# Dots that read their second operand by turns from SBUF and from PSUM, with rings of ten and nine rows

## The chip, the cores and the metric

The kernel runs on one core of a Trainium2 chip. The metric is the device time in microseconds (us) of one execution. Engines are named as the profile does: PE is TensorE, DVE is VectorE, ACT is ScalarE, POOL is GpSimd, SP is SyncE.

## What is computed

A two-layer encoder over 512 positions of width 1024. Each layer has a mixer (state space, gated MLP and sparse attention side by side) and then a PEER retrieval: for each token, 8 heads pick 16 of 16,384 experts, so 128 rows of `peer_u` and 128 rows of `peer_v`, each of 1024 f32, belong to one token. The change touches only the retrieval:

```python
def block_fn(args):                      # 128 tokens
    hx, e, g = args                      # (128,1024), (128,128), (128,128)
    act = jax.nn.gelu(jnp.einsum('tkd,td->tk', peer_u[e], hx))
    return jnp.einsum('tk,tkd->td', g * act, peer_v[e])
```

`hx` is h2, the normalised and modulated input of the retrieval. The `k`-th dot of a block is `peer_u[e[:, k]] . hx` for all 128 tokens at once.

## The kernel before

The 512 positions are four blocks of 128 tokens, one token per partition, and two layers make eight (layer, block) pairs. The program runs in ten legs, g = 0 to 9. In leg g the mixers of pair g run, and beside them, woven into the same engine queues, the U part (dots) of the retrieval of pair g-1, and the V part (weighted sum): the second half of pair g-2's sum, then the first half of pair g-1's. Legs 1 to 7 have both mixers and retrieval; leg 8 has no mixers left, so dots and sums alone; leg 9 is the rest of the last sum. By the profile the dots of legs 1 to 8 begin at 237, 623, 1051, 1475, 1934, 2354, 2788 and 3222 us, and the last dot ends at 3566 us.

**U part.** POOL issues one indirect DMA (a gather, line 294) per `k`: 128 rows of 4 KB, one per partition, into a slot of `ringU`, ten slots. VectorE waits for the landing and multiplies the slot with h2 and sums along the row (line 1033, one instruction and a readout of the accumulator), 128 times a leg. A slot's next gather waits on the semaphore `dots`. h2 is held in PSUM, `h2p`, two banks wide; it is written once a leg, at the leg's end, from `hh` in SBUF (line 1572), because `hh` is reused by the next leg's mixers. Which dots run between which mixer stages on VectorE is written out by hand (`DOTS`, `DOTS_FIRST`, `gathered(n)`).

**V part.** POOL issues gathers of `peer_v` (line 305) into `ringV`, ten slots. TensorE takes four rows at a time (`mix`, line 629): a step waits until its four rows have landed and then issues 16 matmuls of 512 columns into `py`, and each row's second matmul raises the semaphore `mixed`, on which the slot's next gather waits. The steps are placed by hand as well (`MIX`, `MIX_FIRST`).

**Order on POOL.** One queue carries both kinds: per turn of its loop four U gathers, each behind its `dots` wait, then four V gathers, each behind its `mixed` wait. `NU` and `NV` are the slot counts. At the end of a leg POOL issues the first `NV` V gathers of the next leg, then waits for the routing (`routed`) and issues the first `NU` U gathers. In the tail (leg 9) both rings serve V rows (`tail_row`), so `NU + NV` slots.

**Other traffic.** SP loads 2 MB weight tiles into `wring`, on the same 16 DMA engines. The indices of a gather (`idx_g`, `idx_w`, `idxP`) lie in SBUF.

Of the kernel before, what the change touches and what calls it, by code (L numbers as in the profile page):

```python
# [27 lines left out]
D = 1024  # L28
# [12 lines left out]
NEXP = NKEY * NKEY  # L41
PAR_W, RAW_W = 2820, 288
NC = 4 * 16 + 12 * 4
NU, NV = 10, 10
NSTEP = T // 4
HS, HE = NSTEP // 2, HK // 2
NWM = 4
# [58 lines left out]
def build(nc, A, out):  # L106
    ctx = ExitStack()
    with ctx:
        def sb(name, cols, dt=F32, rows=128):
            return ctx.enter_context(nc.sbuf_tensor(name, [rows, cols], dt))  # L110

        def ps(name, cols):
            return ctx.enter_context(nc.psum_tensor(name, [128, cols], F32))
# [12 lines left out]
        hh, hT = sb("hh", D), sb("hT", D)  # L126
# [32 lines left out]
        py = ps("py", D)  # L159
        pj = [ps("pj0", 512), ps("pj1", 512)]  # L160
        pw = ps("pw", 2 * 512)
        h2p = ps("h2p", D)
        x_mid = nc.dram_tensor("x_mid", [SEQ, D], F32, kind="Internal").ap()
        g_rows = nc.dram_tensor("g_rows", [24, 128], F32, kind="Internal").ap()
        ux = A["peer_u"].rearrange("l e d -> (l e) d")
# [62 lines left out]
        def up_row(n, k):  # L228

            at = HK * (n - 1) + k  # L230
            return ringU[at % NU], landU[at % NU], 16 * (at // NU + 1)
# [764 lines left out]
        def _(v):  # L996
# [10 lines left out]
            def leg(l, b, mixers, u, v_, g):  # L1007
# [9 lines left out]
                def note(ins):  # L1017

                    chained[0] += 1
                    ins.then_inc(S["chain"], 1)  # L1020
# [4 lines left out]
                def gathered(n):  # L1025

                    if u is None:
                        return
                    while done[0] < n:
                        k = done[0]  # L1030
                        buf, land, count = up_row(g, k)
                        v.wait_ge(land, count)
                        v.tensor_tensor_reduce(out=buf[:, :], in0=buf[:, :], in1=h2p[:, :],  # L1033
                                               scale=1.0, scalar=0.0, op0=ALU.mult, op1=ALU.add,
                                               accum_out=acts[:, k:k + 1]).then_inc(S["dots"], 1)
                        done[0] += 1
# [70 lines left out]
                def discretised():  # L1107
# [10 lines left out]
                    else:  # L1118
                        v.wait_ge(S["params"], 16)
                    gathered(dots_by(b, "prepared", 0))  # L1120
                    gathered(dots_by(b, "prepared", 1))
                    are, aim, ldt = (raw[:, 256 + 8 * i:264 + 8 * i] for i in range(3))
                    dt, lre, mag = sm8(3), sm8(4), sm8(5)
# [3 lines left out]
                    link(v.tensor_tensor(sm8(6), lre, dt, ALU.mult))  # L1127
                    exp8(mag, sm8(6), -87.0, 88.0)
                    gathered(dots_by(b, "prepared", 2))

                    th, n, mq, r, r2 = sm8(7), sm8(8), sm8(9), sm8(10), sm8(11)
# [438 lines left out]
                if mixers:  # L1570
                    v.wait_ge(S["hh_sb"], 2)
                    note(v.tensor_copy(h2p[:, :], hh[:, :]))
                    note(v.tensor_copy(gate_g[:, :], gate_w[:, :]))
                    note(v.tensor_copy(idx_g[:, :], idx_w[:, :]))
                meet(v, "dve")
            legs(v, leg)


# [161 lines left out]
```

## Time and profile before

| | us |
|---|---|
| median of 3 runs | 3677.37 |
| lowest, highest | 3648.36, 3684.82 |
| the profiled execution's time | 3679.89 |
| its span, first to last instruction | 3678.1 |

| engine | busy us | share of the span |
|---|---|---|
| DVE | 2181.2 | 59% |
| POOL | 1946.7 | 53% |
| PE | 1833.7 | 50% |
| ACT | 276.0 | 8% |

The page read on has the following facts. The 1024 dots are the largest group, 1208 us of VectorE. The gathers are POOL's whole work: 2048 of them. They moved 1074 of the 1265 MB, and the core's traffic averages 344 GB/s; the DMA engines' busy share is 0.8 or 0.9 in most slices. TensorE's granted clock averages 0.69 of full speed. The chain that ended last is spread: VectorE 31% of the span, PE 13%, POOL 11%, DMA 9%, and a third of it has no named engine. No engine is busy all the time, so what a change is worth depends on where it falls: a busy share says how much work there is, the chain and the waits say who is waited for.

### The profile page before, as it was taken

The numbers are of one execution on the slowest core, as the hardware profiler recorded it, in microseconds if no ns is written. First come the engines' busy times: TensorE is split into PE (matmuls) and PEld (weight loads), VectorE is DVE, ScalarE is ACT, GpSimd is POOL, SyncE is SP. The second block draws the span as 40 slices with busy tenths as digits, with TensorE's granted clock in tenths as the row PEclk, the third lists the DMA queues.
The fourth block names the chain that finished last, engine by engine and source line by source line (L and its number), as shares of the span: only waits on it lengthen the run. The fifth ranks groups of instructions, "written<-read, shape, count | busy, mean of one in ns | idle before, by whom it ended". The sixth has DMA issues, their size and how long they took to land.

```text
span 3678.1 us, 30934 instructions
## 1 busy us (share of the span) xinstructions
PE 1833.7 (50%) x10458; PEld 951.5 (26%) x10458; DVE 2181.2 (59%) x5828; ACT 276.0 (8%) x795; POOL 1946.7 (53%) x2067
## 2 busy tenths in 40 slices
PE   6857353746446473443636454364634546233335
PEld 4535131413223140221304122141413323000001
DVE  6266758575657748755475755666565774754430
ACT  1211100001000110001100010000100010000000
POOL 0022556466545656545655555556555555566664
PEclk8777586767567685766757677676766678555657
DMA  6777899889978999879988899889997899899997
GB/s 244 314 283 304 301 409 361 337 340 370 382 302 346 368 368 376 322 275 338 392 338 347 341 352 412 328 352 359 363 368 300 339 344 363 332 373 367 382 367 303
DMA packets 311970, 1265.38 MB, mean 344 GB/s; under 512 B 34917, under 2 KB 35197, under 8 KB 301318
## 3 DMA queue, kind: packets, MB, share of 16 engines
q0 software_dynamic: 294912, 1073.87, 76.2%
q1 hardware_dynamic: 14598, 157.29, 10.6%
q10 hardware_dynamic: 2304, 32.25, 2.1%
q8 instruction: 84, 1.38, 0.1%
q14 instruction: 72, 0.59, 0.0%
HBM read 1259.07 MB, written 4.21 MB: 343 GB/s over the span
## 4 chain that ended last, share of the span: by engine, by line
DVE 31%; another core or an unknown queue 17%; issue 17%; PE 13%; POOL 11%; DMA 9%; ACT 1%; SPq 0%; DVEq 0%; ACTq 0%; POOLq 0%
DVE ringU L1033 15%; POOL ringV L305 6%; DMA ringU<-in_peer_u,idx_g 5%; POOL ringU L294 5%; PE pj L733 3%; PE py L629 3%; PE pj L931 2%; DMA ringV<-in_peer_v,idxP 2%; DMA ringU<-in_peer_u,idx_w 1%; DVE pr L1466 1%; DMA wring<-in_w_mod 1%; PE pj L821 1%; DVE pr L1463 1%; DVE wk L1398 1%
## 5 line engine op out<-in xcount | busy, mean ns | idle before, releaser
L1033 DVE CUSTOM_DVE_ANT_0 ringU<-ringU,h2p 128x1024 f32<-128x1024 f32 x1024 | 1208.1, 1217 | 469.4 <-DMA ringU<-in_peer_u,idx_g 331.1
L305 POOL DMA_INDIRECT ringV<-in_peer_v,idxP x994 | 948.5, 954 | 821.6 <-PE py L629 357.1
L629 PE MATMUL py<-ringV,wm 128*32 128x512 f32 x3976 | 782.5, 872 | 895.3 <-DMA ringV<-in_peer_v,idxP 613.2
L294 POOL DMA_INDIRECT ringU<-in_peer_u,idx_g x944 | 890.3, 943 | 567.7 <-DVE acts L1033 309.2
L629 PEld LDWEIGHTS py<-ringV,wm 128*32 128x32 f32 x3976 | 157.4, 141 | 1400.5 <-issue 1389.7
L733 PE MATMUL pj<-hT,wring 128*128 128x128 f32 (+1 forms) x2560 | 330.4, 292 | 128.4 <-ACT hT L424 96.3
L733 PEld LDWEIGHTS pj<-hT,wring 128*128 128x128 f32 (+1 forms) x2560 | 316.7, 201 | 157.1 <-ACT hT L424 101.7
L294 POOL DMA_INDIRECT ringU<-in_peer_u,idx_w x80 | 75.1, 939 | 302.6 <-DVE gate_w L1544 226.9
L931 PE MATMUL pj<-wring,mixT 128*128 128x512 f32 x256 | 123.9, 643 | 37.9 <-issue 37.1
L902 PE MATMUL pj<-hT,ckv_all 128*128 128x128 f32 x320 | 69.0, 362 | 122.0 <-issue 73.9
L1304 DVE TENSOR_TENSOR wk<-pw,cosT 128x512 f32<-128x512 f32 x16 | 11.1, 691 | 196.7 <-remote 152.4
L886 PE MATMUL pw<-ckvT_all,hh 128*128 128x128 f32 (+3 forms) x128 | 65.1, 612 | 103.3 <-issue 58.8
L644 PE MATMUL pj<-ident,wk 128*128 128x128 f32 x168 | 44.3, 371 | 114.3 <-DVE wk L1411 38.8
L902 PEld LDWEIGHTS pj<-hT,ckv_all 128*128 128x128 f32 x320 | 57.2, 254 | 151.7 <-issue 94.4
L1438 DVE TENSOR_TENSOR wk<-pj,gate 128x512 f32<-128x512 f32 x16 | 11.1, 691 | 127.7 <-PE pj L931 61.9
L1058 DVE TENSOR_TENSOR py<-py,g2g 128x1024 f32<-128x1024 f32 x8 | 9.8, 1231 | 126.9 <-PE py L629 98.4
L1033 DVE DVE_READ_ACCUMULATOR2_ANT acts<- 128x1 f32 x1024 | 83.9, 82 | 0.0
L1417 DVE CUSTOM_DVE_ANT_0 wk<-wk,pw 128x128 f32<-128x128 f32 (+3 forms) x64 | 31.0, 484 | 87.9 <-remote 76.7
L931 PEld LDWEIGHTS pj<-wring,mixT 128*128 128x128 f32 x256 | 52.0, 207 | 110.4 <-issue 109.3
L399 ACT ACTIVATE pr<-pj 128x512 f32<-128x512 f32 x64 | 36.5, 570 | 556.7 <-remote 267.4
L821 PE MATMUL pj<-wk,par 128*32 128x128 f32 x384 | 45.8, 339 | 51.6 <-DVE state L1329 51.6
L886 PEld LDWEIGHTS pw<-ckvT_all,hh 128*128 128x128 f32 x128 | 28.3, 269 | 152.6 <-issue 103.0
(322 smaller groups left out, 2155.2 us busy)
## 6 DMA issues: line engine op xcount, KB each, us to landing
wring<-in_w_in SPq DMA_DIRECT2D x24, 2048.0 KB
wring<-in_w_out SPq DMA_DIRECT2D x16, 2048.0 KB
wring<-in_peer_w_q SPq DMA_DIRECT2D x16, 2048.0 KB
wring<-in_w_mod SPq DMA_DIRECT2D x10, 2048.0 KB
ringV<-in_w_mod ACTq DMA_DIRECT2D x10, 2048.0 KB, 11.8
ringV<-in_peer_v,idxP POOLq DMA_INDIRECT x994
ringU<-in_peer_u,idx_g POOLq DMA_INDIRECT x944
ringU<-in_w_mod ACTq DMA_DIRECT2D x4, 2048.0 KB, 12.3
```

The lines of the kernel that those rows point to most:

```text
L294: pool.indirect_dma_start(out=buf[:, :], out_offset=None, in_=ux, in_offset=bass.IndirectOffsetOnAxis(ap=idx[:, k:k + 1], axis=0),).then_i ...
L305: pool.indirect_dma_start(out=buf[:, :], out_offset=None, in_=vx, in_offset=bass.IndirectOffsetOnAxis(ap=idx[:, at:at + 1], axis=0),).then ...
L629: mm = t.matmul(py[32 * j:32 * j + 32, c * 512:(c + 1) * 512], wm[e % 2][:, at:at + 32], summed(4 * m + j)[0][:, c * 512:(c + 1) * 512], s ...
L644: m = t.transpose(dst, src, ident[:, :])
L733: mm = t.matmul(dst, wt[:, k * gc + c0:k * gc + c0 + width], hT[:, k * 128:(k + 1) * 128], start=k == 0, stop=k == KT - 1)
L821: mm = t.matmul(dst, C[:, cs], wk[:, at + m * 128:at + (m + 1) * 128], start=i == 0, stop=i == 3)
L886: t.matmul(pw[:, (h % 2) * 512:(h % 2) * 512 + W], q, ckvT_all[:, 0:W], start=True, stop=True).then_inc(S["lg_ps"], 1)
L902: mm = t.matmul(pj[1][:, (h % 4) * 128:(h % 4 + 1) * 128], ckv_all[:, s * 128:(s + 1) * 128], hT[:, (h % 2) * 512 + s * 128:(h % 2) * 512 ...
L931: mm = t.matmul(pj[n][:, :], mixT[:, k * 128:(k + 1) * 128], wt[:, k * 512:(k + 1) * 512], start=k == 0, stop=k == KT - 1)
L1033: v.tensor_tensor_reduce(out=buf[:, :], in0=buf[:, :], in1=h2p[:, :], scale=1.0, scalar=0.0, op0=ALU.mult, op1=ALU.add, accum_out=acts[:, ...
L1398: link(v.match_replace(sc, top8[:, :], sc, GONE))
L1463: note(v.max(v16[:, f, 8:16], r16[:, f, :]))
```

## The change

Four edits. A second copy of h2, `h2g`, is allocated in SBUF (128 x 1024 f32, 4 KB per partition). It is written at the end of each leg by one more VectorE copy beside the one into `h2p`. Dots with an even `k` multiply with `h2g`, those with an odd `k` with `h2p`; slot, destination, accumulator and semaphore stay as they were. And `ringV` has nine slots in place of ten, which frees the 4 KB that `h2g` takes.

```diff
-NU, NV = 10, 10
+NU, NV = 10, 9
...
-        h2p = ps("h2p", D)
+        h2p, h2g = ps("h2p", D), sb("h2g", D)
...
-                        v.tensor_tensor_reduce(out=buf[:, :], in0=buf[:, :], in1=h2p[:, :],
+                        v.tensor_tensor_reduce(out=buf[:, :], in0=buf[:, :], in1=(h2p if k % 2 else h2g)[:, :],
...
                     note(v.tensor_copy(h2p[:, :], hh[:, :]))
+                    note(v.tensor_copy(h2g[:, :], hh[:, :]))
```

`NV` enters in three places besides the allocation: the row numbers and waits of POOL's loop (`r - NV + 1`), the number of V gathers issued ahead for the next leg, and the number of slots of the tail. POOL's loop bound `T - min(NU, NV)` goes from 118 to 119, which in steps of four are 30 turns either way.

## Rows read from the trace of the kernel before

**Rows 1.** the page's part 1: busy us, share of the span, instructions

```profile
PE 1833.7 (50%) x10458; PEld 951.5 (26%) x10458; DVE 2181.2 (59%) x5828; ACT 276.0 (8%) x795; POOL 1946.7 (53%) x2067
```

**Rows 2.** the page's part 5, costliest groups: xcount | busy us, mean ns | idle before, releaser

```profile
L1033 DVE CUSTOM_DVE_ANT_0 ringU<-ringU,h2p 128x1024 f32<-128x1024 f32 x1024 | 1208.1, 1217 | 469.4 <-DMA ringU<-in_peer_u,idx_g 331.1
L305 POOL DMA_INDIRECT ringV<-in_peer_v,idxP x994 | 948.5, 954 | 821.6 <-PE py L629 357.1
...
L294 POOL DMA_INDIRECT ringU<-in_peer_u,idx_g x944 | 890.3, 943 | 567.7 <-DVE acts L1033 309.2
```

**Rows 3.** busy time in two stretches: the third leg, and the dots of leg 8

```profile
core 0: us, PE busy (x) PEld busy (x) DVE busy (x) ACT busy (x) POOL busy (x), PEclk, DMA share, GB/s
1051.00:1469.00 418.00, 224.92 (x1269) 115.98 (x1269) 270.35 (x677) 34.43 (x92) 240.50 (x253) 0.72 0.93 360
3222.00:3566.00 344.00, 110.89 (x500) 21.27 (x500) 164.96 (x281) 3.29 (x14) 227.37 (x244) 0.59 0.97 374
```

**Rows 4.** the chain that ended last, legs 1 to 7, by line

```profile
by line: another core or an unknown queue 19.5%; DVE ringU L1033 17.9%; issue 17.8%; DMA ringU<-in_peer_u,idx_g 6.3%; POOL ringV L305 3.6%; PE pj L733 2.8%; POOL ringU L294 2.4%; PE py L629 2.4%; PE pj L931 1.6%; DMA ringU<-in_peer_u,idx_w 
```

**Rows 5.** the same chain in leg 8's stretch, 3222 to 3566 us

```profile
by line: POOL ringU L294 27.5%; POOL ringV L305 24.5%; issue 19.0%; another core or an unknown queue 9.5%; DMA ringV<-in_peer_v,idxP 9.0%; PE py L629 5.2%; DMA ringU<-in_peer_u,idx_g 3.9%; DVE ringU L1033 2.4%; DVE wts L1043 0.1%; DVE wts L
```

**Rows 6.** who waited for whom, legs 1 to 7: us in total, times, longest

```profile
PE py L629 <- DMA ringV<-in_peer_v,idxP: 404.0, 63, 14.9
POOL ringU L294 <- DVE acts L1033: 361.7, 113, 33.8
POOL ringV L305 <- PE py L629: 351.0, 63, 32.3
```

**Rows 7.** the same for leg 8, 3222 to 3566 us

```profile
DVE ringU L1033 <- DMA ringU<-in_peer_u,idx_g: 159.3, 30, 9.4
...
POOL ringV L305 <- remote: 41.5, 10, 5.5
```

**Rows 8.** timeline, 306 to 311 us: start, us, engine, line; dots, scan products, gathers

```profile
306.50 1.22 DVE L1033 CUSTOM_DVE_ANT_0 ringU<-ringU,h2p 128x1024 f32<-128x1024 f32 x1
306.85 0.94 POOL L294 DMA_INDIRECT ringU<-in_peer_u,idx_g  x1 [6.05 <-DVE acts L1033]
...
307.64 1.22 DVE L1033 CUSTOM_DVE_ANT_0 ringU<-ringU,h2p 128x1024 f32<-128x1024 f32 x1
308.09 0.94 POOL L294 DMA_INDIRECT ringU<-in_peer_u,idx_g  x1 [0.30 <-DVE acts L1033]
...
308.78 1.22 DVE L1320 TENSOR_TENSOR wk<-wk,cosT 128x1024 f32<-128x1024 f32 x1
309.33 1.48 POOL L294 DMA_INDIRECT ringU<-in_peer_u,idx_g  x1 [0.30 <-issue]
```

**Rows 9.** timeline, around 2577 us: a reduce with both inputs in SBUF

```profile
2577.41 1.23 DVE L1063 CUSTOM_DVE_ANT_0 py<-xs 128x1024 f32<-128x1024 f32 x1
2577.47 1.96 POOL L305 DMA_INDIRECT ringV<-in_peer_v,idxP  x1 [0.31 <-issue]
```

**Rows 10.** VectorE's groups with forms kept apart: two SBUF inputs, one SBUF input

```profile
L1323 DVE TENSOR_TENSOR wk<-wk,sinT 128x1024 f32<-128x1024 f32 x8 | 10.0, 1245 | 0.3
...
L1324 DVE TENSOR_TENSOR wk<-wk,cosT 128x1024 f32<-128x1024 f32 x8 | 9.7, 1215 | 0.0
...
L1411 DVE TENSOR_SCALAR wk<-wk,cols 128x512 f32<-128x512 f32 x16 | 8.1, 505 | 0.6
...
L1073 DVE SCALAR_TENSOR_TENSOR xs<-xs,cols,wk 128x1024 f32<-128x1024 f32 x4 | 5.1, 1287 | 0.1
```

**Rows 11.** timeline in leg 8: gathers for V and a mixing step

```profile
3361.35 0.94 POOL L305 DMA_INDIRECT ringV<-in_peer_v,idxP  x1 [4.03 <-remote]
...
3362.59 0.94 POOL L305 DMA_INDIRECT ringV<-in_peer_v,idxP  x1 [0.30 <-issue]
...
3367.73 3.64 PE L629 MATMUL py<-ringV,wm 128*32 128x512 f32 x16 [8.58 <-DMA ringV<-in_peer_v,idxP]
```

**Rows 12.** line 1572, today's copy of h2 into PSUM: ns min/median/max

```profile
L1572 DVE COPY h2p<-hh x8: 1228/1228/1228, 231.7 to 3218.2; 128x1024 f32<-128x1024 f32 x8
```

## The prediction

> **What bounds the kernel now.** I read the busy shares first. No engine is near full: VectorE works 2181 us of 3678, POOL 1947, TensorE 1834 [rows 1]. So I read which work is large and which the change touches: the 1024 dots at 1217 ns, and the gathers at 954 and 943 ns [rows 2]. In a queue of gathers that waits for nothing, one starts 1.24 us after the other (3361.35, 3362.59), 0.94 us of instruction and 0.30 us between [rows 11].
>
> Then two stretches side by side [rows 3]. In leg 3 (418 us) POOL has some 253 gathers: 253 x 1.24 = 314 us, so about 104 us are true waiting, and VectorE is busy 65%. In leg 8 (344 us) there are 244 gathers, 303 us of 344 at 1.24 us each: POOL is nearly full, VectorE 48%. The chain says the same. In legs 1 to 7 it lies on VectorE's dots (17.9%), on waits without a named engine (19.5% and 17.8%), and only 6.0% on POOL, with some 6% more on landings of U rows [rows 4]. In leg 8 it is 52% gather instructions and, with the 0.30 us between them ("issue", 19%) and the landings (13%), some 84% gather supply [rows 5]. The waits agree: in leg 8 VectorE waits 159 us for U rows [rows 7]; in legs 1 to 7 POOL itself waits, 362 us for dots and 351 us for mixing steps [rows 6]. Legs 1 to 7 can swallow delays of POOL, leg 8 can't.
>
> **The even dots themselves.** 512 dots get two inputs in SBUF. The trace has products of the same size with both inputs in SBUF: 1215 ns (line 1324), 1245 ns (line 1323), and a reduce like the dot, both inputs in SBUF, at 1.23 us [rows 9, 10]. Against 1217 ns that is -2 to +28 ns, so -1 to +14 us on 512 dots. I take 0: the nearest instruction of the kind, the reduce, lies 16 ns off, and some of it comes from its output in PSUM.
>
> **What the even dots do to POOL.** This is the change's main cost. In rows 8 two gathers run under dots that read PSUM and take 0.94 us each; the next, at 309.33, begins 0.55 us into a product with both inputs in SBUF (308.78 to 310.00) and takes 1.48 us, ending 0.81 us after it. In rows 9 a gather begins 0.06 us into the reduce with both inputs in SBUF and takes 1.96 us, ending 0.79 us after it. So a gather that begins under a VectorE instruction with two SBUF inputs stands until that ends, then does its last 0.8 us. It loses what is left of that instruction less some 0.1 us, at most 1.1 us. Today no dot does that; half of them will.
>
> How many meet: even dots cover 512 x 1.217 = 623 us of the 3329 us from the first dot to the last, 19%. Some 1950 gathers begin in that time, so 365 of them fall into an even dot, and each loses between nothing and 1.1 us, 0.57 on average. Together 208 us of POOL time. In leg 8: 64 x 1.217 = 78 us of 344, 23% of 244 gathers, 55 x 0.57 = 31 us. Legs 1 to 7: 177 us.
>
> What passes: in leg 8 the 84% above, 26 us. In legs 1 to 7 the chain is on POOL or on a landing in about 13% of the time [rows 4]; one late gather also makes those queued behind it late, so I take 17%: 177 x 0.17 = 30 us. The bounds are 0 (all swallowed by the 713 us that POOL waits there) and 177 us (none).
>
> The Trainium skill (SBUF — State Buffer, Who interferes with whom) states that a VectorE instruction with two SBUF inputs contends with a GpSimd instruction that reads SBUF, and infers that descriptor generation is not held up, as it needs the write interface. By that inference the term would be 0 and the sum 37 us; the gathers at 309.33 and 2577.47 speak against it [rows 8, 9].
>
> **Nine slots for V.** POOL's turn n still waits for mixing step n, but brings rows 4n+9 to 4n+12 instead of 4n+10 to 4n+13. So the last row that a step needs is the third gather of its turn, no longer the second: it is issued and lands 1.24 us later. Rows 11 show the pattern: turn at 3361.35, second gather at 3362.59, step at 3367.73 after a wait for a V row, 5.1 us after that gather. TensorE waits that way 63 times in legs 1 to 7 [rows 6]; in leg 8 POOL in turn waits 10 times ("remote") for the step [rows 7]. Leg 8: 10 x 1.24 = 12 us. Legs 1 to 7: 63 x 1.24 = 78 us on TensorE, of which I take 20% as passing, since other work stands between a step and the chain: 16 us (bounds 0 and 78). Leg 9 has 19 slots instead of 20 for 64 rows, each freed once a step is done: 1 to 2 us, I take 2. What is queued behind a later step on TensorE are the mixers' matmuls, for which ACT and VectorE wait.
>
> **The second copy.** One instruction at each leg's end, eight in all. Today's copy takes 1.228 us with its output in PSUM [rows 12]; a one-input instruction with both ends in SBUF takes 505 ns for 512 columns [rows 10], so near 0.9 us for 1024. Bounds 0.5 and 1.23 us. It stands ahead of the leg's hand-over and all engines wait for that: 8 x 0.9 = 7 us. The first dot of the next leg still waits for its row.
>
> **Sum.** Stalled gathers 26 + 30, nine slots 12 + 16 + 2, copies 7: 93 us. The profiled execution took 3679.9 us, 2.5 us over the median of the runs; 3679.9 + 93 = 3773, and I say **3770 us**, 2.5% slower. Nothing in the change shortens any row that I found.
>
> **Rivals.**
>
> *Swallowed.* POOL's waits in legs 1 to 7 take the stalls, and the later V rows are met by a TensorE that is busy elsewhere. For it: 713 us of POOL waiting [rows 6] only 6% of the chain on POOL [rows 4], and in leg 8 a DMA share of 0.97 [rows 3], so that transfers, not their issue, may set the pace there. Against it: the chain of leg 8 [rows 5]. What is left is about half of leg 8's 38 us and the copies: 3680 + 19 + 7 = 3706, within 1%. It decides if a stall in legs 1 to 7 passes at less than 5%.
>
> *Locked in step.* Dots in a burst start 1.14 us apart (306.50, 307.64), so an even one every 2.28 us; gathers are 1.24 us apart. A gather freed at an even dot's end is followed by one that starts 1.24 us later, just after the next even dot began, and loses its whole length. Then each even dot costs up to 1.05 us: 512 x 1.05 = 538 us, 2.6 times the 208. The stall terms go from 56 to 145 us: 3862. Against it: bursts are short, as the dots are strewn between mixer stages, and in leg 8 they follow landings.
>
> *Half speed.* An even dot takes twice as long. It would add 512 x 1.2 = 614 us of VectorE time; dots are 17.9% of the chain over 2985 us, 534 us, and seven eighths of the 1208 us of dots, 1057, stand there, so half passes: 307 us, 4080 with the rest. The Trainium skill (Vector Engine (DVE) Microarchitecture Reference, Points that are easy to get wrong) states that a scalar-tensor-tensor shape with two non-bf16 SBUF sources halves its throughput. Line 1073 is one, 1287 ns for 1024 columns, and the reduce at 2577.41 takes 1.23 us, neither of them halved [rows 9, 10].
>
> *Faster.* The dot with both inputs in SBUF turns out shorter than one that reaches into PSUM, and the chain's dots shrink. It decides the sign when it outweighs 93 us: as half of the dot time passes, at 0.36 us less per even dot; for 1% faster 0.5 us. 512 x 0.55 x 0.5 = 141 less: 3630. The nearest row is 1210 to 1245 ns, so little speaks for it.
>
> **How the numbers follow.** Forecast, 3720 to 3840: 0.56. Swallowed: 0.21. Locked in step: 0.14. Half speed: 0.03. Faster: 0.06. About 1%, 37 us, is what a measurement of this kernel can tell from no change. Slower than 3717: 0.56 + 0.14 + 0.03 = 0.73; within 1%: 0.21; faster by over 1%: 0.06. For the range I take swallowed in part (from 3690) and locked in step (to 3875), and leave out the two far cases and half of swallowed.
>
> **What the profile will show.** Right if: dots against `h2g` at 1.21 to 1.25 us; gathers' mean up from some 950 to about 1050 ns (208 us over 1950 is 0.107 each) with the longest near 2.0 us, and the long ones begun under even dots; leg 8 the leg that stretches most for its length, by some 38 us of 344; POOL's waits in legs 1 to 7 down. Wrong if gathers under even dots stay at 0.94 us (then only 37 us are left), if their mean passes 1200 ns (locked in step), or if leg 8 stands still.

## The result, and the profile after

The changed kernel takes 3600.07 us (median of 10 runs, 3591.41 to 3619.31) against 3669.58 for the kernel before beside it (10 runs, 3648.36 to 3684.86). The ratio is 0.982, 95% interval 0.979 to 0.984: 1.8% faster, 70 us, where 2.5% slower was forecast.

First the busy line, which answers to [rows 1], then the costliest groups, which answer to [rows 2] (line, engine, operation, tiles | busy us, mean ns | idle before):

```profile
PE 1827.7 (51%) x10458; PEld 949.7 (26%) x10458; DVE 2192.0 (61%) x5836; ACT 276.4 (8%) x795; POOL 2232.8 (62%) x2067
...
L305 POOL DMA_INDIRECT ringV<-in_peer_v,idxP x994 | 1087.0, 1094 | 596.6 <-issue 276.6
...
L294 POOL DMA_INDIRECT ringU<-in_peer_u,idx_g x944 | 1031.5, 1093 | 477.9 <-issue 263.2
L1033 DVE CUSTOM_DVE_ANT_0 ringU<-ringU,h2g 128x1024 f32<-128x1024 f32 x512 | 626.4, 1224 | 541.6 <-DMA ringU<-in_peer_u,idx_g 389.1
L1033 DVE CUSTOM_DVE_ANT_0 ringU<-ringU,h2p 128x1024 f32<-128x1024 f32 x512 | 623.0, 1217 | 47.9 <-remote 16.7
```

The dots did what was forecast: 1224 ns against 1217, 4 us in all. POOL is busy 286 us longer for the same 2048 gathers; the mean of the two large groups went from about 950 to 1094 ns. Here is what becomes of gathers under a burst of dots (timeline, 322 to 331 us, POOL, then two of the even dots on VectorE):

```profile
322.23 1.68 POOL L294 DMA_INDIRECT ringU<-in_peer_u,idx_g  x1 [17.16 <-DVE acts L1033]
324.21 1.98 POOL L294 DMA_INDIRECT ringU<-in_peer_u,idx_g  x1 [0.30 <-issue]
326.50 1.98 POOL L294 DMA_INDIRECT ringU<-in_peer_u,idx_g  x1 [0.31 <-issue]
328.79 1.98 POOL L294 DMA_INDIRECT ringU<-in_peer_u,idx_g  x1 [0.30 <-issue]
...
324.16 1.22 DVE L1033 CUSTOM_DVE_ANT_0 ringU<-ringU,h2g 128x1024 f32<-128x1024 f32 x1
...
326.45 1.22 DVE L1033 CUSTOM_DVE_ANT_0 ringU<-ringU,h2g 128x1024 f32<-128x1024 f32 x1
```

That is the rival "locked in step": one gather per 2.29 us, from the second row on each begun 0.05 us into an even dot and ended 0.8 us after it. It is there in bursts only: 490 gathers in all take over 0.96 us, against 95 before. So the cost that was forecast exists, larger than forecast, and the kernel is faster all the same. The waits of legs 1 to 7 (237 to 3175 us; us, times, longest), against [rows 6]:

```profile
PE py L629 <- DMA ringV<-in_peer_v,idxP: 647.8, 91, 16.9
...
POOL ringU L294 <- DVE acts L1033: 225.5, 78, 22.5
POOL ringV L305 <- PE py L629: 223.8, 69, 28.6
```

POOL waits 263 us less (449 for 713), TensorE waits more for V rows. From the dots' starts and ends, stage by stage, in the two profiled executions:

| us | before | after |
|---|---|---|
| start to the first dot | 237.2 | 237.4 |
| legs 1 to 7, first dot to leg 8's first | 2984.5 | 2906.5 |
| leg 8, first dot to last | 344.5 | 346.1 |
| from there to the end | 111.9 | 117.7 |

All of the gain, 78 us, is in legs 1 to 7. Leg 8, where gathers are the chain [rows 5] and the stalls were to cost 38 us with the nine slots, grows by 1.6. The busy times of the same two stretches as in [rows 3], leg 8 first (344 us of it, begun 2 us before its first dot), then leg 3; the columns are those of [rows 3]:

```profile
3142.00:3486.00 344.00, 107.87 (x495) 21.07 (x499) 162.75 (x278) 3.28 (x14) 246.41 (x240) 0.57 0.97 370
1029.00:1443.00 414.00, 221.08 (x1269) 118.62 (x1269) 271.18 (x679) 34.59 (x92) 279.49 (x253) 0.72 0.94 360
```

In leg 8 POOL is 19 us busier and the DMA share is 0.97 as before. That fits a pace set by the transfers, with room for their issue; no run tests it. In leg 3 POOL is 39 us busier in 4 us less.

**Where the gain is to be seen.** At the start of each leg TensorE turns h (line 724, 16 matmuls in two groups), ACT scales and shifts each group (line 424), and then TensorE begins the projections (line 733). The first such hand-over under gathers, leg 1 of the kernel before (timelines of PE, ACT and the first and last POOL rows; start, us, ..., idle before and what ended it):

```profile
248.15 3.75 PE L724 MATMUL pj<-hh,xs 128*128 128x128 f32 x16 [15.28 <-DVE hh L1275]
263.62 10.29 PE L733 MATMUL pj<-hT,wring 128*128 128x128 f32 x64 [11.71 <-issue]
...
250.24 1.50 ACT L424 ACTIVATE hT<-pj,mcol 128x128 f32<-128x128 f32 x4 [10.62 <-issue]
262.06 1.50 ACT L424 ACTIVATE hT<-pj,mcol 128x128 f32<-128x128 f32 x4 [10.32 <-remote]
...
247.75 0.94 POOL L294 DMA_INDIRECT ringU<-in_peer_u,idx_g  x1 [0.30 <-issue]
...
261.41 0.94 POOL L294 DMA_INDIRECT ringU<-in_peer_u,idx_g  x1 [0.30 <-issue]
```

TensorE was done at 251.90. ACT's second group starts at 262.06, and the trace's event for the semaphore that line 724 raises stands at 262.04: the completion was 10 us under way. All that time POOL started a gather every 1.24 us without a gap; the one at 261.41 is its last until 296 us. ACT's own completions aren't late: the projections start 1.56 us after its last group began. After the change, same place:

```profile
248.01 3.75 PE L724 MATMUL pj<-hh,xs 128*128 128x128 f32 x16 [15.14 <-issue]
253.36 10.29 PE L733 MATMUL pj<-hT,wring 128*128 128x128 f32 x64 [1.60 <-ACT hT L424]
```

From the start of the last line 724 matmul to the first of line 733, legs 1 to 7: before 12.1, 14.8, 15.0, 2.0, 12.8, 15.3, 15.1 us, 87 in all; after 2.0, 4.1, 7.9, 4.3, 5.9, 7.4, 3.2, 35 in all. That is 52 us less, beside the 78 us that these legs are shorter. Leg 4, the one with 2.0 us before, is the one in which POOL stood: its last gather had begun at 1527.24, over 6 us before TensorE finished the first group. In legs 2, 3, 5, 6 and 7 before, the last completion came 2.7 to 4.8 us after POOL's last gather had begun.

The mixing steps show the same. In leg 8 of the kernel before one step ends at 3314.55; its four completions, and the four of the next step (ended 3325.89), stand at 3327.57 to 3328.50, mostly 40 to 50 ns apart, after POOL had stopped. First TensorE's rows, then POOL's:

```profile
3310.96 3.59 PE L629 MATMUL py<-ringV,wm 128*32 128x512 f32 x16 [6.65 <-DMA ringV<-in_peer_v,idxP]
3322.25 3.64 PE L629 MATMUL py<-ringV,wm 128*32 128x512 f32 x16 [7.70 <-issue]
...
3321.45 0.93 POOL L294 DMA_INDIRECT ringU<-in_peer_u,idx_g  x1 [0.30 <-issue]
3327.83 0.94 POOL L305 DMA_INDIRECT ringV<-in_peer_v,idxP  x1 [5.45 <-remote]
```

POOL there waits 5.45 us for a completion that is 13 us old, and TensorE had run the whole next step before it was seen, so the work itself wasn't late. Theory LATE COMPLETIONS, then: while gathers are issued back to back, what TensorE has done is seen late by those that wait for it; whatever slows or stops the gathers lets it through, at once or some us later. The held gathers would do that. Over all 256 steps the first completion is seen 2.38 us after the step's end on average before, 1.90 after. The traces hold 903 and 854 of the 1024 completions, so such means are good to a few tenths of a us, and too high rather than too low.

### The profile page after: what moved, and what is told of

It is laid out like the page before. It is cut to its first block and busy times, and to the rows that moved or that the text cites. A ratio compares the mean times of both kernels' runs of the same rounds, so it can differ in the third digit from the quotient of the medians.

```text
span 3607.7 us, 30942 instructions
## 1 busy us (share of the span) xinstructions
PE 1827.7 (51%) x10458; PEld 949.7 (26%) x10458; DVE 2192.0 (61%) x5836; ACT 276.4 (8%) x795; POOL 2232.8 (62%) x2067
## 3 DMA queue, kind: packets, MB, share of 16 engines
q8 instruction: 84, 1.38, 0.1%
## 5 line engine op out<-in xcount | busy, mean ns | idle before, releaser
L305 POOL DMA_INDIRECT ringV<-in_peer_v,idxP x994 | 1087.0, 1094 | 596.6 <-issue 276.6
L294 POOL DMA_INDIRECT ringU<-in_peer_u,idx_g x944 | 1031.5, 1093 | 477.9 <-issue 263.2
L1033 DVE CUSTOM_DVE_ANT_0 ringU<-ringU,h2g 128x1024 f32<-128x1024 f32 x512 | 626.4, 1224 | 541.6 <-DMA ringU<-in_peer_u,idx_g 389.1
L1033 DVE CUSTOM_DVE_ANT_0 ringU<-ringU,h2p 128x1024 f32<-128x1024 f32 x512 | 623.0, 1217 | 47.9 <-remote 16.7
```

The costliest lines, as they stand in the source:

```text
L294: pool.indirect_dma_start(out=buf[:, :], out_offset=None, in_=ux, in_offset=bass.IndirectOffsetOnAxis(ap=idx[:, k:k + 1], axis=0),).then_i ...
L305: pool.indirect_dma_start(out=buf[:, :], out_offset=None, in_=vx, in_offset=bass.IndirectOffsetOnAxis(ap=idx[:, at:at + 1], axis=0),).then ...
L1033: v.tensor_tensor_reduce(out=buf[:, :], in0=buf[:, :], in1=(h2p if k % 2 else h2g)[:, :], scale=1.0, scalar=0.0, op0=ALU.mult, op1=ALU.add ...
```

## The experiments

The ratio is to the kernel before on the same chip, with its 95% interval.

**Which edit is it.** Three theories: RING (the nine slots), HOLD (the held gathers) and BOTH. Two runs with the ring alone, `NU, NV = 10, 9` and `NU, NV = 10, 8`:

> The kernel before with one edit: ringV has nine slots. All dots read the PSUM copy, there is no second copy, so no gather is held under a dot. Theory RING (nine slots bring the gain, the held gathers cost some of it): 3540 to 3600 us, faster than the changed kernel's 3600, gathers at a mean near 950 ns. Theory HOLD (the gathers held under even dots bring the gain, the ring costs): 3670 to 3700 us, no faster than before. Theory BOTH (each gives a part): 3620 to 3650.

Measured: 0.999 (0.996 to 1.001).

> The kernel before with eight slots in ringV and nothing else. Theory RING, if fewer V rows in flight are what helps: at or below the nine-slot kernel, within 30 us. If nine helps only by where a turn's rows fall against the steps of four, eight (a step's last row is then the fourth of its turn) differs from both, and slower than before is possible. Theory HOLD: 3690 to 3740, each slot less costs.

Measured: 1.000 (0.997 to 1.003). One or two V slots less cost nothing and bring nothing that these intervals show (10 us either way); the cost that HOLD expected of eight slots is not there either. RING falls, and so do the 30 us that the forecast gave the ring. The hold alone, ten slots kept and no second copy:

```diff
-                        ... in1=h2p[:, :],
+                        ... in1=(h2p if k % 2 else buf)[:, :],
```

> The kernel before with ten slots in ringV and no second copy, but each even dot multiplies the landed row with itself in place of h2: two inputs in SBUF, so gathers are held, with nothing else changed (the even dots' values are wrong, so the output isn't the reference's; work and traffic are the same). Theory RING: 3690 to 3760 us, slower than before, with gathers at a mean near 1090 ns. Theory HOLD: 3590 to 3620, the whole gain. Theory BOTH: 3630 to 3650.

The even dots' product with h2 is left out in this run. Measured: 0.983 (0.978 to 0.988), the whole gain; the seven hand-overs sum to 29 us. HOLD stands. And the change with every dot on `h2g`:

> The changed kernel with every dot reading the SBUF copy, nine slots: every dot now holds gathers, so gathers should have a mean of about 1250 ns. Theory RING: slower than the changed kernel, 3650 to 3750 us, as twice the hold is paid. Theory HOLD: as fast or faster than it, 3540 to 3600.

Measured: 0.989 (0.981 to 0.997), hand-overs 22 us. Twice as many holding dots bring no more than half of them. They don't hold twice as many gathers either: 637 take over 0.96 us against 490, and the mean is 1118 ns, not the 1250 expected.

**Is it the pace of the gathers.** HOLD says what helps, not why. If LATE COMPLETIONS is right, the dots don't matter, and gathers slowed in any other way do as well. So the kernel before (with nine slots, for room) gets a rest in POOL's queue, a memset of a scratch tile that nobody reads. EVERY stands for 1, 2 or 4 by the run. The expectations call this theory PAUSE, and its rival, that only a hold under the dots helps, LOCK:

```diff
+            def rest():
+                naps[0] += 1
+                if naps[0] % EVERY == 0:
+                    pool.wait_ge(napped, naps[0] // EVERY - 1)
+                    pool.memset(nap[:, :], 0.0).then_inc(napped, 1)
...
                     ).then_inc(land, 16)
+                    rest()
```

> The kernel before with nine V slots (0.999 of before by itself) plus, after each gather, a memset of a 128x128 scratch tile by GpSimd, about 0.15 to 0.3 us each. Nothing on VectorE or TensorE is changed, and no dot reads SBUF twice, so no gather is held. LOCK (the gain needs the hold under the dots itself): each of some 1100 gathers costs 0.15 to 0.3 us more, so no gain or a loss, 0.995 to 1.05. PAUSE (what helps is any room in GpSimd's gather stream, because TensorE's completions reach the other engines late while gathers follow without a gap): 0.98 to 0.995, and the time from the last L724 matmul to the next L733 falls from 12 to 15 us in most legs to 2 to 8.

> As the last, but one memset of a 128x512 tile after every fourth gather (0.5 to 1 us per four gathers, about the same GpSimd time in all). LOCK: no gain or a loss, 0.995 to 1.05. PAUSE by mean rate: the same as the run with a rest after each gather. PAUSE by breaks (what counts is that the stream stops now and then for long enough): better than that run, 0.975 to 0.99.

> As the run with a rest after each gather, with a tile of 128x256, about twice the rest (0.3 to 0.5 us). LOCK: twice that run's loss. PAUSE: near the same gain or somewhat more, 0.975 to 0.995, until GpSimd's own time is the limit.

The next three came after the first three were known:

> The same mean pace as the rest of 128x256 after each gather (about 1.45 us per gather), but as one 128x512 memset after every second gather. If the mean pace of the gathers decides, 0.95 to 0.96 as with the rest after each. If each gather needs its own rest, so that two back to back already hold the completions up: between the rest after every fourth (0.987) and the one after each (0.955), 0.965 to 0.98.

> A longer rest, 128x384 after each gather, about 0.43 us instead of 0.33, so a pace of 1.54 us. With 128x256 the completions already come within 0.01 us, so nothing is left to gain by more rest, and 2048 gathers by 0.10 us are up to 205 us more of GpSimd time on a chain of which GpSimd has 29%: 0.96 to 0.985 of before. If the gain goes on with the rest: under 0.95.

> A rest of 128x192 after each gather, about 0.28 us: a pace of 1.38 to 1.39 us, between the rest of 128x128 (1.33 us, 0.996 of before, hand-overs L724 to L733 still 5 to 15 us) and that of 128x256 (1.44 us, 0.955, hand-overs 2 us). If the late completions give way gradually with the pace: about halfway, 0.97 to 0.98, hand-overs 3 to 10 us. If they give way at once somewhere in between: either 0.985 to 0.995 with hand-overs as at 1.33 us, or 0.945 to 0.955 with hand-overs of 2 us, since GpSimd then spends 0.05 us less on each gather than at 1.44 us.

Measured, by the pace. The pace is from one gather's start to the next in a queue that doesn't wait. "Hand-overs" is the sum over legs 1 to 7 of the time from line 724 to line 733, "first seen" the mean from a mixing step's end to its first completion seen, again from traces that hold 794 to 973 of the 1024:

| run | rest | pace us | ratio | interval | hand-overs us | first seen us |
|---|---|---|---|---|---|---|
| e1, nine slots | none | 1.24 | 0.999 | 0.996 to 1.001 | 85 | 2.21 |
| e5 | 128x128, each | 1.33 | 0.996 | 0.992 to 1.000 | 86 | 2.03 |
| e6 | 128x512, every 4th | 1.25, then 1.65 | 0.987 | 0.983 to 0.991 | 73 | 1.68 |
| e12 | 128x192, each | 1.38 | 0.973 | 0.968 to 0.977 | 34 | 1.92 |
| e8 | 128x256, each | 1.44 | 0.955 | 0.952 to 0.959 | 14 | 0.99 |
| e10 | 128x512, every 2nd | 1.25, then 1.64 | 0.960 | 0.955 to 0.965 | 14 | 0.47 |
| e11 | 128x384, each | 1.54 | 0.994 | 0.991 to 0.996 | 14 | 0.12 |

An engine that is given 677 us of useless work makes the kernel 4.5% faster. The groups of POOL in e8, and leg 1's hand-over there (PE, then ACT, then two gathers with the rest between them):

```profile
L317 POOL DMA_INDIRECT ringV<-in_peer_v,idxP x994 | 955.8, 962 | 248.1 <-issue 152.1 <-PE py L642 93.3 <-remote 2.7
L305 POOL DMA_INDIRECT ringU<-in_peer_u,idx_g x944 | 906.1, 960 | 300.5 <-DVE acts L1046 158.1 <-issue 142.3
L300 POOL MEMSET nap<- 128x256 f32 x2048 | 676.6, 330 | 1.4
```

```profile
253.94 3.75 PE L737 MATMUL pj<-hh,xs 128*128 128x128 f32 x16 [15.96 <-DVE hh L1288]
259.29 8.96 PE L746 MATMUL pj<-hT,wring 128*128 128x128 f32 x64 [1.59 <-ACT hT L437]
...
257.73 1.50 ACT L437 ACTIVATE hT<-pj,mcol 128x128 f32<-128x128 f32 x4 [0.20 <-issue]
...
253.75 0.95 POOL L305 DMA_INDIRECT ringU<-in_peer_u,idx_g  x1 [0.17 <-issue]
254.70 0.33 POOL L300 MEMSET nap<- 128x256 f32 x1
255.19 0.94 POOL L305 DMA_INDIRECT ringU<-in_peer_u,idx_g  x1 [0.17 <-issue]
```

All seven hand-overs take 2 us, the wait of V gathers for TensorE is down from 357 to 93 us [rows 2], and "remote", 200 us of the same group's idle time before, is 2.7. The gathers take 0.96 us on average (0.95 before), so the rest does not lengthen them as the hold does. And the chain that ended last, of which "another core or an unknown queue" was 17% of the span before, has none of it in e8:

```profile
POOL 29%; DVE 25%; DMA 18%; PE 17%; issue 9%; ACT 1%; another core or an unknown queue 0%; SPq 0%; POOLq 0%; ACTq 0%; DVEq 0%
```

Three things follow. The gain comes between 1.33 and 1.44 us, step by step (e12 in between has over half of it; its hand-overs fall to 34 us, while its mixing steps are seen hardly earlier than e5's). The mean pace tells more than a rest behind each gather: e10 has e8's mean, 1.44, and nearly its gain; e6 has 1.35 on average and stands between e5 and e12. And past the turn POOL's own time counts: in e11 completions are seen at once, as in e8, but 217 us more of POOL's time (893.2 against 676.6 us of rests, below) cost 138 us.

```profile
L317 POOL DMA_INDIRECT ringV<-in_peer_v,idxP x994 | 953.7, 959 | 214.6 <-issue 154.7 <-PE py L642 59.9
L305 POOL DMA_INDIRECT ringU<-in_peer_u,idx_g x944 | 907.4, 961 | 254.9 <-issue 139.8 <-DVE acts L1046 115.1
L300 POOL MEMSET nap<- 128x384 f32 x2048 | 893.2, 436 | 1.4
```

Not all came as expected. e5 on its own fits LOCK: PAUSE had 0.98 to 0.995 and hand-overs of 2 to 8 us for it, and they stayed at 86. e8 gained more than PAUSE's 0.975, and e11, expected at 0.96 to 0.985, kept less of the gain, 0.994. e6 came as PAUSE by breaks had it, and e10 and e12 as a gradual effect of the mean pace had them; that e6's breaks count beside its pace is not excluded. LOCK is refuted by e8, in which no dot has both inputs in SBUF.

The number of gathers under way doesn't decide it. By the DMA packets, taken in the order of issue, a gather is landed 5.7 us (median) or 6.8 us (mean) after its start before, and 5.2 or 7.5 us in e8, so the mean isn't shorter where completions are on time. Of e1's 101 mixing steps that end with four or five gathers under way, 61 are seen over 1 us late; of e11's 66 that end with six or more, one is. What no run separates is the issue of the gathers from the flow of their transfers. A rest or a hold slows both, and a completion can come well after the issue has stopped: of 79 mixing steps before whose first completion was seen over 2 us late, 64 were seen when POOL had started no gather for over 1.5 us.

**What the hold costs where it has nothing to win.** e8's kernel with the even dots of the hold-only run:

> The kernel before with nine V slots and the 128x256 rest after each gather (0.955 of before by itself), and on top the hold: even dots multiply the row by itself instead of by h2, so both their inputs are in SBUF. That leaves the even dots' product with h2 out; the odd ones and all else are as they were. LATE COMPLETIONS (the hold helps only because it slows the gather stream and so lets TensorE's completions through, which the rest already does): the hold now only costs, as the sum of the prediction had it. Some 250 to 490 held gathers by 0.5 to 0.6 us are 130 to 290 us of GpSimd time, part of it under cover: 0.96 to 1.00 of before, so slower than the rest alone by 0.5 to 4%. If the hold has a gain of its own (a shorter dot, less PSUM traffic, anything else): 0.93 to 0.955, its 1.7% on top.

Measured: 1.002 (1.000 to 1.005), 4.7% slower than the rest alone. With completions on time anyhow (hand-overs 14 us, first seen 0.21 us), the hold costs 170 us (3638.0 less 3467.6) for 224 us more of POOL (2866.8 against 2642.8). The expectation had 0.96 to 1.00, slower than the rest alone by 0.5 to 4%; the cost was at its upper end and just beyond. e8 and e9 ran on different chips, on which the kernel before takes 3628.4 and 3624.7 us. Legs 1 to 7 grow from 2757 to 2919 us and leg 8 from 350 to 365.

```profile
L317 POOL DMA_INDIRECT ringV<-in_peer_v,idxP x994 | 1065.9, 1072 | 224.0 <-issue 153.4 <-PE py L642 68.6 <-remote 2.1
L305 POOL DMA_INDIRECT ringU<-in_peer_u,idx_g x944 | 1007.8, 1068 | 278.2 <-DVE acts L1046 153.7 <-issue 124.5
```

**Where in the leg it counts.** One stop of POOL per leg, at the hand-over, with all else as before (nine slots). The first attempt had the wait ahead of the third pass (`if mixers and i == 8`):

> The kernel before with nine V slots, and one wait more per leg: before the third pass of its U and V gathers (some 16 gathers into the leg) GpSimd waits for TensorE's second group of L724 matmuls. It costs GpSimd a stop of 1 to 4 us per leg. If the late hand-over L724 to L424 to L733 at the leg's start (12 to 15 us in six or seven of eight legs) is caused by the gather stream, it falls to about 2 us in all eight legs; if it also is what sets the time, the gain is up to 6 x 11 = 66 us, 0.982 to 0.985. If the late releases all over the leg count, and not this one alone, hand-overs fall to 2 us but the gain is a small part, 0.99 to 0.998. LOCK, or another cause of the late hand-over: it stays at 12 to 15 us, and the time at 0.998 to 1.005.

Measured: 0.998 (0.994 to 1.001), hand-overs 78 us. It says nothing of the question: POOL first issues ten U gathers with the new routing and two passes more, so the gather behind the wait came at 657.0 us in leg 2, with line 724 (726 in this kernel) done at 627.7. So once more, earlier:

```diff
+                        if mixers and i == 0 and b:
+                            pool.wait_ge(S["hT_ps"], 2)
                         for r in range(NV + i, min(NV + i + 4, T)):
```

> The kernel before with nine V slots; in legs 1 to 3 and 5 to 7 GpSimd waits for TensorE's second group of L724 matmuls before the first V gathers of its first pass, so after some four gathers with the new indices, while these matmuls still run (in the last attempt the wait stood after 16 such gathers and was reached only 7 to 26 us after them in most legs). It stops GpSimd once a leg for 2 to 8 us. If late completions give way to a stop, the hand-over L724 to L733 falls from 13 to 15 us to 2 to 6. If then the leg's start is where the time goes, 6 x 9 = 54 us are gained, 0.983 to 0.99. If the many late completions later in the leg count alike, 10 us at the start are taken up by the next wait, and the time stays at 0.993 to 1.0. If the hand-over is late for a reason other than the gathers, it stays at 13 to 15 us.

Measured: 0.981 (0.976 to 0.986), on a chip where the kernel before takes 3667.76 us: 65 us less (51 to 88 by the interval), somewhat more than the 54 expected. The timeline of leg 3 (PE, ACT, POOL; lines 724, 733 and 424 are 726, 735 and 426 here):

```profile
1039.51 3.78 PE L726 MATMUL pj<-hh,xs 128*128 128x128 f32 x16 [1.09 <-issue]
1045.85 4.42 PE L735 MATMUL pj<-hT,wring 128*128 128x128 f32 x23 [2.56 <-ACT hT L426]
...
1042.90 2.90 ACT L426 ACTIVATE hT<-pj,mcol 128x128 f32<-128x128 f32 x8 [7.72 <-PE pj L726]
...
1039.02 0.94 POOL L294 DMA_INDIRECT ringU<-in_peer_u,idx_g  x1 [0.31 <-issue]
1043.56 0.94 POOL L305 DMA_INDIRECT ringV<-in_peer_v,idxP  x1 [3.61 <-PE pj L726]
```

POOL stands for 3.61 us and the hand-over takes 3.0 us instead of 15. In legs 2, 3, 5, 6 and 7 the first completion is seen 3.8 to 3.9 us after POOL's last gather began, so a stop lets it through, but not at once. The sum over legs 1 to 7 is 22 us, 65 less than before, and the time falls by about as much, while the mixing steps' completions stay late (2.18 us). So this one hand-over is on the path that sets the time and passes nearly in full, as far as the interval tells, and it alone is worth what the change brought. It isn't all that late completions cost: e8 has 8 us less of it than this run and gains 2.6% more, which must come from the other places. How the change's own gain divides between the hand-overs, 52 us of it, and the rest was not separated.

## Why the prediction was wrong

**The sign: "Nothing in the change shortens any row that I found."** That sentence is the step that failed. It looked for shorter instructions and shorter waits for named engines. What was shortened are waits that [rows 4] showed and that I passed over: 19.5% "another core or an unknown queue" and 17.8% "issue" of the chain in legs 1 to 7. On a single core there is no other core; at the hand-over in leg 1 and at 3327.57, the release that the profile couldn't match was a completion of TensorE that came 10 and 13 us after its work. In e8, where they come on time, the share is 0%; e1, which is as slow as the kernel before, has 14.7% in these legs, so the share varies by some points from one execution to the next. A sum that takes a third of the chain as fixed, and only adds to the rest, can't come out negative.

**The rivals.** The one on the faster side had the wrong mechanism, a shorter dot; the dots became 7 ns longer. No case had a gain by slower gathers: a mechanism with two signs, POOL's time as cost, completions as gain.

**Stalled gathers, 208 us of POOL.** The mechanism was right: a gather that begins under an even dot stands until its end and then takes 0.8 us more, up to 1.99 us. The loss of one was right too, 0.58 us on average where 0.57 was forecast. The count was too small: 465 gathers begin under an even dot, not 365, of which 162 lose over 0.9 us, as in the bursts locked in step. They lose 269 us together against 208. POOL as a whole is 286 us busier; all gathers over 0.96 us lose some 304 us after and 24 us before. The Trainium skill (SBUF — State Buffer, Who interferes with whom) has the contention of two-input VectorE instructions with GpSimd's reads; that is seen here. Its inference that descriptor generation is not held up isn't: 386 of the 465 take over 0.96 us, up to 1.99.

**What passes, 26 + 30 us.** Right in neither place. In leg 8 the 84% were refuted: POOL is 19 us busier and the leg grows by 1.6, as the rival "swallowed" had it from the DMA share of 0.97. In legs 1 to 7 the 17% hold for neither side: with completions late, the stalls more than pay for themselves; with completions on time, 170 of 224 us pass (e9, over the whole kernel), 76%. That a chain has only 6% on POOL tells what passes as long as what it now waits for stays.

**Nine slots, 30 us.** Measured 0: e1 and e4 show no difference at nine and at eight. TensorE's waits for V rows in legs 1 to 7 do grow, from 404 us to 438 with nine slots and 542 with eight, and to 648 with the whole change, but that doesn't lengthen the kernel: the share taken as passing, 20%, and leg 8's 12 us were the terms that were wrong. Of the three parts only the tail's is seen, 5.8 us where 2 were taken.

**The even dots, 0; the copies, 7.** Right in size: 4 us, and eight copies of some 0.72 us each (6 us). "Half speed" is excluded at 1224 ns.

**What was to show it.** "Gathers' mean up to about 1050 ns", the longest near 2.0 us, and POOL's waits down all came (1094 ns, 1.99 us, 263 us less), though the time went the other way: they test the stalls, not what passes. "Leg 8 stretches most" did not come, and a leg 8 that stands still was named as a sign of a wrong forecast.

## What to carry to other kernels

Where a chain of waits has a large share without a named releaser on one core, lay the end of the work beside the start of the one that waited for it before forecasting anything: a gap of 10 us at a hand-over that elsewhere takes 2 is a cost, and may be the one that the change moves. A queue that issues indirect gathers back to back can be too fast: try a short rest behind each (here 0.33 us, 4.5% faster) or a wait at the one hand-over that matters (1.9%) before making transfers or dots cheaper. The change studied is a costly way to the same end: its hold slows the gathers as a side effect and costs 170 us where nothing is left to win. e8's kernel, which computes all that the kernel before does, beats it and the single wait (0.955 against 0.982 and 0.981). The best pace is narrow here: 1.33 us brings 0.4% or nothing, 1.44 us 4.5%, 1.54 us 0.6%.

## What the runs showed that was not expected

TensorE's completions are seen up to 13 us late (the longest case followed here) while POOL starts a gather every 1.24 us, and within 0.01 us (median of the mixing steps in e8, e9, e10 and e11) at a mean pace of 1.44 us or more. By the completions that the traces hold, 89 of 256 steps are over 1 us late in e1, 26 in e8 and 2 in e11. What is held back isn't lost: it comes out at 40 to 50 ns apiece once the gathers have paused, 3.8 to 3.9 us after the start of the last gather in five legs of e13 and 6 us after it in the case at 3321.45. By what path a gather's issue, or the transfers that it starts, hold back TensorE's completions, and not ACT's at the hand-overs, no run here shows.
